# Even mixer: head norms inside the differential attention, out projection begun between its last items

### What is the reference?

```python
def even_mixer(h, w_in, conv_a, q_gain, k_gain, lam_vecs, subln, w_out, lam_init):
    proj = h @ w_in
    a_b, a_c, a_x, qd, kd, vd = jnp.split(proj, [...], axis=-1)
    y_a = a_b * causal_dwconv(a_c * a_x, conv_a)          # 512 features
    q = rmsnorm_2(qd.reshape(B, S, 4, 2, 64), q_gain)     # k likewise
    ...
    o = diff_attention(q[0], q[1], k[0], k[1], v, lam)    # 4 heads of 128
    o = rmsnorm_2(o, subln) * (1.0 - lam_init)            # one norm per head
    y_b = o.transpose(0, 2, 1, 3).reshape(B, S, 512)
    return jnp.concatenate([y_a, y_b], axis=-1) @ w_out
```

### What does the change do?

The last two projection slabs take two attention steps each (before: three and two), and the very last is computed in halves of its inputs, so that the first four operand tiles may be overwritten after its second quarter (`mixer_half`). The norms of heads 0, 1 and 2 are made while the attention goes on: squares in steps 7, 11 and 15 of ScalarE, sums in steps 8, 12 and 16 of TensorE (the first two into halves of score banks that these items leave unused), inverse roots in steps 8, 12, 16, scaling in steps 9, 13, 18. The operand tiles are cut in steps 15 to 18, in the order 0, 1, 4, 5, 2, 3, 6, 7, and tiles 0, 1, 4, 5 and 2 of the first out slab are computed between the last items; the last head's tile is filled by tiles of the second out slab. VectorE copies a finished head first in its step (`outs_first`), before maxima and probabilities. The split of one out slab and of the memory change places.

```diff
-DIFF_QUARTERS, DIFF_ENDS = spread_quarters([3, 3, 3, 3, 3, 2])
+DIFF_QUARTERS, DIFF_ENDS = spread_quarters([3, 3, 3, 3, 2, 2])
+DIFF_WEIGHTS = {i: d for i, d in DIFF_ENDS.items() if d < EVEN_SLABS - EVEN_FIRST - 1}
+DIFF_OPERANDS = [0, 1, 4, 5, 2, 3, 6, 7]
...
+            if c == AT_EVEN + EVEN_SLABS:
+                return 6
...
+        def head_sums():
+            return ps[:, 4:6, 256:512]
...
-            def quarter_features(c, q):
+            def quarter_features(c, q, halves_first=False):
...
-                j = q // 2
-                for k in range(KT // 2 * (q % 2), KT // 2 * (q % 2 + 1)):
+                j, upper = (q % 2, q // 2) if halves_first else (q // 2, q % 2)
+                for k in range(KT // 2 * upper, KT // 2 * (upper + 1)):
...
+                if q == 1 and halves_first:
+                    mm.then_inc(mixer_half, 1)
...
# TensorE
+                        if scored is not None:
+                            scored(i)
                         parts = score_parts(i, *items[i])
...
+            def out_tile(c, k, first=False, last=False):
+                pe.wait_ge(op_ready, n["op"] + DIFF_OPERANDS.index(k) + 1)
+                for j in range(2):
+                    o, w = acc(c, j), slice((j * KT + k) * P, (j * KT + k + 1) * P)
+                    mm_(o, w_hi[:, c % 4, w], op_hi[:, k, :], start=first, stop=False)
+                    mm_(o, w_hi[:, c % 4, w], op_lo[:, k, :], start=False, stop=False)
+                    mm = mm_(o, w_lo[:, c % 4, w], op_hi[:, k, :], start=False, stop=last)
+                if last:
+                    mm.then_inc(slab_done, 1)
+
+            def head_sum(h):
+                pe.wait_ge(sq_ready, n["sq"] + 1)
+                for j in range(2):
+                    mm = mm_(head_sums()[:, j, :], ones, sq[:, n["sq"] % 2, j * 256:(j + 1) * 256],
+                             start=True, stop=True, skip_group_check=True)
+                mm.then_inc(sq_summed, 1)
...
+            def diff_scored(i):
+                if i in (8, 12):
+                    head_sum(i // 4 - 2)
+                elif i in (10, 14):
+                    pe.wait_ge(rs_ready, n["job"])
+
             def diff_between(i):
-                for q in DIFF_QUARTERS.get(i, []):
-                    quarter_features(AT_EVEN + EVEN_FIRST + q // 4, q % 4)
+                if i < len(DIFF_ITEMS):
+                    for q in DIFF_QUARTERS.get(i, []):
+                        c = AT_EVEN + EVEN_FIRST + q // 4
+                        quarter_features(c, q % 4, c == out_slab - 1)
+                elif i == len(DIFF_ITEMS):
+                    sum_squares(1, ones, SEQ, 4)
+                    start_slab(out_slab)
+                    pe.wait_ge(e_ready, n["it"] + len(DIFF_ITEMS))
+                    out_tile(out_slab, 0, first=True)
+                    out_tile(out_slab, 1)
+                elif i == len(DIFF_ITEMS) + 1:
+                    out_tile(out_slab, 4)
+                    out_tile(out_slab, 5)
+                else:
+                    out_tile(out_slab, 2)
...
-            project(AT_EVEN + EVEN_SLABS, 4, memory=True)
+            out_tile(out_slab, 3)
+            out_tile(out_slab, 6)
+            sum_squares(1, ones, SEQ, 5)
+            start_slab(out_slab + 1)
+            pe.wait_ge(pt_copied, n["it"])
+            pe.wait_ge(tile_ready, TILES_DIFF + 4)
+            out_tile(out_slab + 1, 0, first=True)
+            out_tile(out_slab + 1, 1)
+            out_tile(out_slab + 1, 4)
+            out_tile(out_slab, 7, last=True)
+            for k in (5, 2, 3, 6, 7):
+                out_tile(out_slab + 1, k, last=(k == 7))
+            sum_rows(MEM)
+            project(out_slab, first=2)
...
# ScalarE
+            def head_rms():
+                inverse_rms(P, src=head_sums())
+            def last_rms():
+                inverse_rms(P, bank=4)
+            def memory_and_weights():
+                load_memory(0)
+                high(AT_EVEN + EVEN_SLABS + 2)
...
-                      c + EVEN_FIRST, DIFF_ENDS)
-            load_memory(0)
-            square_made(ev_q[:, 0, :])
-            for h in range(4):
-                if h < 3:
-                    square_made(ev_q[:, h + 1, :])
-                inverse_rms(P)
+                      c + EVEN_FIRST, DIFF_WEIGHTS,
+                      {8: head_rms, 12: head_rms, 16: last_rms, 17: memory_and_weights},
+                      {7: lambda: square_made(ev_q[:, 0, :]), 11: lambda: square_made(ev_q[:, 1, :]),
+                       15: lambda: square_made(ev_q[:, 2, :])})
+            square_made(ev_q[:, 3, :])
+            inverse_rms(P, bank=5)
+            memory_high(0)
             high(AT_EVEN + EVEN_SLABS + 3)
-            memory_high(0)
...
# VectorE
+                    if i >= 4 and outs_first:
+                        outs(i0 + i - 4, i - 4)
                     if i < N:
                         maxs(i0 + i, i)
                     if 1 <= i <= N:
                         probs(i0 + i - 1, i - 1)
-                    if i >= 4:
+                    if i >= 4 and not outs_first:
                         outs(i0 + i - 4, i - 4)
...
+            def scale_head(h):
+                apply(ev_q[:, h, :], ev_q[:, h, :], stat[:, 35:36])
+            def first_operands():
+                dve.wait_ge(mixer_half, 1)
+                for t in range(2):
+                    operand(t, ev_y[:, t, :])
+            def head_operands():
+                dve.wait_ge(slab_done, AT_EVEN + EVEN_SLABS)
+                for h in range(2):
+                    operand(4 + h, ev_q[:, h, :])
+            def gated_operands():
+                out_gate(1)
+                for t in range(2, 4):
+                    operand(t, ev_y[:, t, :])
+            def third_head():
+                scale_head(2)
+                operand(6, ev_q[:, 2, :])
...
-                      diff_out, c + EVEN_FIRST, diff_between, DIFF_ENDS)
-            for t in range(4):
-                operand(t, ev_y[:, t, :])
-            dve.wait_ge(tile_ready, TILES_DIFF + 4)
-            for h in range(4):
-                apply(tmp[:], ev_q[:, h, :], stat[:, 35:36])
-                operand(4 + h, tmp[:])
+                      diff_out, c + EVEN_FIRST, diff_between, DIFF_WEIGHTS,
+                      {9: lambda: scale_head(0), 13: lambda: scale_head(1), 14: lambda: scale_gated(1),
+                       15: first_operands, 16: head_operands, 17: gated_operands, 18: third_head},
+                      outs_first=True)
+            low(AT_EVEN + EVEN_SLABS + 2)
+            scale_head(3)
+            operand(7, ev_q[:, 3, :])
```

More of the change, by code:

```diff
@@ L335, in build @@
         gated_x = sem("gated_x")
+        mixer_half = sem("mixer_half")
         bias_ready = sem("bias_ready")
@@ L490, in to_features @@
             def to_features(c, off=0, hi=op_hi, lo=op_lo, kt=KT, cols=SEQ, wait=None, last=False,
-                            meanwhile=0, pieces=False):
+                            pieces=False):
                 if not pieces:
@@ L501, in to_features @@
                             start_slab(c)
-                    if meanwhile and 1 <= k <= meanwhile:
-                        sum_squares(1)
                     if wait is not None:
@@ L621, in mlp, with project @@
                 n["h"] += FT
[L623 to L628, removed]
+            def project(at, memory=False, first=0):
+                for d in range(first, DOWN):
+                    to_features(at + d, wait=(op_ready, n["op"]) if d == 0 else None, last=(d == DOWN - 1))
                     if memory and d == 1:
@@ L673, in eighth_positions, with attention @@
                     mm.then_inc(slab_done, 1)
-            def attention(slabs, items, score_parts, p_blocks, outputs, turn_banks, between):
+            def attention(slabs, items, score_parts, p_blocks, outputs, turn_banks, between, scored=None):
                 i0, N, T = n["it"], len(items), len(turn_banks)
@@ L917, in diff_out @@
                 mm.then_inc(pv_ready, 1)
-            def diff_between(i):
-                for q in DIFF_QUARTERS.get(i, []):
-                    quarter_features(AT_EVEN + EVEN_FIRST + q // 4, q % 4)
-            pe.wait_ge(bias_ready, 1)
-            attention(AT_EVEN + EVEN_FIRST, DIFF_ITEMS, diff_scores, diff_blocks, diff_out, [0], diff_between)
-            project(AT_EVEN + EVEN_SLABS, 4, memory=True)
+            out_slab = AT_EVEN + EVEN_SLABS
+            def out_tile(c, k, first=False, last=False):
[7 more added lines that the diff above has]
+                    mm.then_inc(slab_done, 1)
@@ new lines, in head_sum @@
+            def head_sum(h):
[4 more added lines that the diff above has]
+                mm.then_inc(sq_summed, 1)
+                n["sq"] += 1
+                n["job"] += 1
+            def diff_scored(i):
[3 more added lines that the diff above has]
+                    pe.wait_ge(rs_ready, n["job"])
@@ new lines, in _ @@
+            pe.wait_ge(bias_ready, 1)
```

(29 more changed lines are left out.)

### What did one profiled run look like?

One profiled execution on the slowest core, in us unless ns is written; L12 is line 12 of the kernel. 1 busy time (PEld: TensorE's weight loads), 2 busy tenths in 40 slices (PEclk: granted clock), 3 DMA queues, 4 the chain that ended last, 5 costly groups with the idle time before them and its releaser, 6 DMA issues.

```text
span 2643.0 us, 32136 instructions
## 1 busy us (share of the span) xinstructions
PE 2599.3 (98%) x12690; PEld 2134.4 (81%) x12690; DVE 1558.7 (59%) x1902; ACT 907.2 (34%) x1169; POOL 0.2 (0%) x4
## 2 busy tenths in 40 slices
PE   8999999889999999999999999999999999999999
PEld 6888887668888888877888888888887888888887
DVE  6444465676434358477655756566347656674745
ACT  4222243543212135434442423234136443432322
POOL 0000000000000000000000000000000000000000
PEclk9999999999999999999999999999999999999999
DMA  5222232103323222311322232323210132222222
GB/s 173 102 91 99 94 112 92 35 17 110 102 92 101 92 102 96 112 64 67 127 96 80 81 112 79 111 80 124 101 66 1 64 128 96 79 98 95 95 96 80
DMA packets 36596, 240.68 MB, mean 91 GB/s; under 512 B 3952, under 2 KB 6912, under 8 KB 8320
## 3 DMA queue, kind: packets, MB, share of 16 engines
q1 hardware_dynamic: 35008, 234.12, 25.8%
q10 hardware_dynamic: 1472, 4.94, 0.6%
HBM read 236.94 MB, written 2.10 MB: 90 GB/s over the span
## 4 chain that ended last, share of the span: by engine, by line
PE 92%; DVE 6%; ACT 1%; issue 1%; DMA 0%; SPq 0%; DVEq 0%; ACTq 0%
PE ps L508 24%; PE ps L510 24%; PE ps L509 24%; PE ps L1101 2%; PE ps L524 1%; PE ps L525 1%; PE ps L526 1%; PE ps L1048 1%; PE ps L1082 1%; PE ps L536 1%; PE ps L640 1%; PE ps L642 1%; PE ps L641 1%; PE ps L1113 1%; DVE w_lo L1778 1%
## 5 line engine op out<-in xcount | busy, mean ns | idle before, releaser
L508 PE MATMUL ps<-op_hi,w_hi 128*128 128x512 f32 x2112 | 833.2, 394 | 12.3 <-DVE op_lo L1692 8.9
L510 PE MATMUL ps<-op_hi,w_lo 128*128 128x512 f32 x2112 | 824.5, 390 | 0.0
L509 PE MATMUL ps<-op_lo,w_hi 128*128 128x512 f32 x2112 | 824.2, 390 | 0.0
L1160 ACT ACTIVATE w_hi<-w_raw 128x2048 fp32r<-128x2048 f32 x217 | 414.4, 1910 | 505.7 <-PE ps L510 344.7
L1778 DVE TENSOR_TENSOR w_lo<-w_raw,w_hi 128x2048 fp32r<-128x2048 f32 x217 | 497.1, 2292 | 52.2 <-ACT w_hi L1160 36.0
L508 PEld LDWEIGHTS ps<-op_hi,w_hi 128*128 128x128 f32 x2112 | 397.6, 188 | 101.4 <-issue 17.9
L509 PEld LDWEIGHTS ps<-op_lo,w_hi 128*128 128x128 f32 x2112 | 397.7, 188 | 86.1 <-issue 3.8
L510 PEld LDWEIGHTS ps<-op_hi,w_lo 128*128 128x128 f32 x2112 | 397.5, 188 | 83.2
L1743 DVE SCALAR_TENSOR_TENSOR x<-ps,x 128x512 f32<-128x512 f32 x134 | 92.6, 691 | 329.3 <-PE ps L510 311.6
L508 PE MATMUL ps<-h_hi,w_hi 128*128 128x512 f32 x692 | 274.1, 396 | 0.0
L510 PE MATMUL ps<-h_hi,w_lo 128*128 128x512 f32 x692 | 273.6, 395 | 0.0
(11 more groups left out here) (310 smaller groups left out, 3013.1 us busy)
## 6 DMA issues: line engine op xcount, KB each, us to landing
w_raw<-in_wstream_dram SPq DMA_DIRECT2D x217, 1024.0 KB, 4.9
w_raw<-in_wstream_dram SPq DMA_DIRECT2D x8, 256.0 KB, 7.6
x<-in_x_dram SPq DMA_DIRECT2D x4, 512.0 KB, 6.9
cr_m<-in_mem_dram ACTq DMA_DIRECT2D x2, 1024.0 KB, 4.7
out_dram<-x SPq DMA_DIRECT2D x3, 512.0 KB, 2.6
ev_s<-in_alibi_dram ACTq DMA_DIRECT2D x1, 1024.0 KB, 4.9
m_c<-in_rope_dram ACTq DMA_DIRECT2D x1, 704.0 KB, 4.2
pl_p<-in_p_dram ACTq DMA_DIRECT2D x1, 512.0 KB, 3.4
```

What stands on the lines that cost most here:

```text
L508: mm_(o, w_hi[:, c % 4, w], hi[:, k, 0:cols], start=(k == 0), stop=False)
L509: mm_(o, w_hi[:, c % 4, w], lo[:, k, 0:cols], start=False, stop=False)
L510: mm = mm_(o, w_lo[:, c % 4, w], hi[:, k, 0:cols], start=False, stop=(k == kt - 1))
L1160: f_(w_hi[:, c % 4, :], w_raw[:, c % 2, :], ACT.Copy).then_inc(w_hi_ready, 1)
```

### How fast was the old version?

| what | value |
|---|---|
| time, median of 3 runs | 2646.32 us (2642.56 to 2646.37) |
| profiled execution: time | 2644.92 us |
| profiled execution: span | 2643.0 us |
| busy share TensorE / VectorE / ScalarE | 98% / 59% / 34% |
| chain that ended last, share on TensorE | 92% |
| granted TensorE clock over the span | 0.996 |
| TensorE busy, 1120 to 1160 us / 1160 to 1210 / 1210 to 1237 / 1237 to 1275 | 40.00 / 47.73 / 22.61 / 38.00 us |
| VectorE busy in the same stretches | 26.11 / 36.31 / 21.28 / 24.81 us |
| VectorE idle before the maxima of item 11 | 2.54 us |
| VectorE: one operand cut in two parts / scaling of a head / copy of a head | 0.43 + 0.69 / 0.75 / 0.69 us |
| ScalarE: one square / logarithm / exponential of 128x512 | 0.61 / 0.69 / 0.63 us |
| VectorE: low part of one slab | 2.29 us |

### What was expected?

TensorE, busy for 98% of the span, was taken as the bound; 8.3 us of waits and slow clock less 0.9 us for new waits gave 7.4 us less, so 2639 us, range 2635 to 2644.

### Faster or slower?

The edit hardly moved the run time (-0.43%).

The kernel after the change takes 2634.28 us (median of 6 runs, 2631.49 to 2636.86), the kernel before 2645.95 us beside it (6 runs, 2642.56 to 2646.60). The ratio is 0.9957, 95% interval 0.9948 to 0.9967, which is 11.4 us less (8.7 to 13.8 us); the two medians lie 11.7 us apart. The profiled execution took 2633.68 us, its span is 2631.9 us instead of 2643.0.

A forecast was written before the change was run, and what follows sets the result against it.

The forecast's parts named there:

- At most 8.3 us can go: TensorE from 1120 to 1275 us: waits of 6.7 us plus 1.6 us of slow clock are all that can be saved.
- I take 0.3 us at each of three heads: Head sums on TensorE wait for ScalarE's squares, made behind a step's exponentials: 0.3 us each, 0.9 us off the gain.
- The first operands and the clock: Out projection's start: the 2.9 us operand wait and the slow clock (0.94 over 27 us, 1.6 us) should go.
- the credit to the out tiles put between the last items: Out tiles of 1.36 us fill TensorE's waits behind the last items, so waits of 2.9 and 0.9 us and slow clock go.
- Copies first in their step should free the 2.1 us: Two TensorE waits for VectorE's copies of finished heads, 2.1 us, go; VectorE stood idle 2.5 us before that step's maxima.
- The slack at the end: VectorE delivers each operand at least 1 us before its tile; the memory's row sum, due about 1 us later, adds nothing.
- That nothing later swallows the gain: After the changed stretch: the whole 7.4 us saving reaches the kernel time, with nothing later to swallow it.

### Why the prediction came out as it did

The prediction was 2639 us with a range of 2635 to 2644; the kernel took 2634.28 us. The direction was right, and so were the waits that it named as the source of the gain. The gain of 7.4 us was too low, because two of its steps failed: a ceiling of 8.3 us on what could go, and 0.9 us taken off for waits that did not come.

"The stretch" below is the time from the first bias matmuls of this attention to the row sum of the memory, which follows two complete slabs of the out projection; TensorE does the same work in it in both kernels.

**Main cause of the outcome.** TensorE waited seven times in this stretch and now never does, and its clock no longer falls: the stretch took 133.98 us before and takes 124.30 us, 9.7 us less, repeated at 124.26 us. The waits went because the first operands are cut earlier, out tiles fill the time between the last items, and VectorE copies a finished head first in its step. What was given back, term by term (where no experiment isolates a wait, as its idle time and 0.23 us, which is an estimate): the wait for the first operands of the out projection 2.9 us and the slow clock behind it 1.4 us; the two waits for copied heads 2.5 us; the two waits for copied turns at the end (0.23 and 0.89 us of idle) about 1.6 us, estimated; two waits for a bank (0.20 and 0.39 us of idle) about 1.0 us, the second of them estimated. That makes 9.4 of the 9.7 us; 0.3 us are not assigned. No part that was tried alone does it; the norms inside the loop were not tried alone. The head copies first in their step, put into the kernel before, took 1.1 us off the stretch (2.5 us won at the waits, 1.4 us lost again at a bank and to a longer slow clock). The first operands cut earlier, alone, took off 3.1 us. With everything but the out tiles between the last items, 5.8 us; with everything but the copies first, 6.3 us.

**"At most 8.3 us can go": the ceiling was too low.** This step failed. It added up idle times (6.7 us) and the slow clock (1.6 us), and the seven waits, with the slow clock behind the longest, were worth 9.4 us. A wait in a stream of matmuls costs more than the idle time that its row shows. Matmuls of 128x512 start 0.23 us apart and have a length of 0.39 us in the rows: the next starts while the last still runs. A wait takes away that overlap, 0.16 us, and the matmuls right behind it took 0.07 us longer in all (four matmuls of a head's sum 1.10 us behind a wait, 1.03 us without). With the squares put behind the exponentials, a wait of 1.30 us of idle time lengthened its step by 1.53 us and one of 0.47 us by 0.70 us; with the copies moved alone, waits of 1.09 and 0.97 us gave back 1.32 and 1.21 us. So 0.23 us came on top of each of these short waits, and some 1.4 us if it is the same for all six; the long wait of 2.88 us gave back 2.93, since there only 0.05 us of overlap was to be had: without the wait the first matmul of the out projection starts at 1228.82 us and the products before it end at 1228.87. The Trainium skill, TensorE: Matmul & The Clock Gate, in Step-by-step: what each phase is for, says that a stream hides the draining of one matmul under the filling of the next, while an isolated one can't; these traces agree, with 0.23 us from start to start beside 0.39 us of length.

**"I take 0.3 us at each of three heads": the subtraction was wrong.** This step failed by a misreading of the diff. The prediction took off 0.9 us because the sum of each finished head, a new stop for TensorE inside the attention, would wait for its square. It placed the squares of the finished heads behind a step's exponentials on ScalarE. The diff puts them ahead: the dictionary with the squares is the argument `ahead`, that with the inverse roots the argument `beside`. In the trace of the kernel after, head 1's square ends at 1191.0 us and TensorE takes it up at 1194.33 us: over 3 us of slack where none was assumed, and no wait at any of the three heads. The coupling itself is real and was even sized too low: with the squares moved behind the exponentials two sums waited, 1.30 and 0.47 us, and the stretch took 2.23 us more.

So of the 2.3 us between the forecast 7.4 us and the 9.7 us of the stretch, 0.9 us are this term, 1.1 us the ceiling, and 0.3 us are not assigned.

**The first operands and the clock.** That the wait for the first operands and the slow clock would go held: the wait of 2.88 us went, and with it the half clock. Six matmuls of the first tile took 2.70 us before, and 1.47 us in the kernel whose only difference was the earlier cuts; with the sum behind them that is 1.4 us, where the prediction had 1.6 from a clock of 0.94 over 27 us, a part of which was idle time. The prediction gave the credit to the out tiles put between the last items, and that was not so: with those tiles moved behind the last item the wait of 2.88 us stayed away, but two waits of 1.14 and 0.90 us for copied turns stood in its place, the second with half clock behind it, 3.9 us in all. The early cuts remove the long wait, the tiles the waits for the turns. The clock was 0.50 from 1233.3 to 1236 us and 1.00 from 1240 us on; the two levels are 1.2 and 2.4 GHz. The Trainium skill, TensorE: Matmul & The Clock Gate, Part 1: The HAM clock gate, describes that clock as a gate which is half closed by default and which activity opens; the rows agree, with 0.50 behind the wait and 1.00 once TensorE had worked on.

**The copies first.** "Copies first in their step should free the 2.1 us" held, and gave 2.5 us. Not foreseen was what hangs on them: with the copies put last in the otherwise full change the stretch took 3.4 us longer, 0.9 us of it because the sums of two heads then wait 0.20 us each for the squares.

**The slack at the end.** The prediction gave the operands at least 1 us of lead and the row sum of the memory about 1 us. No wait appeared. Seven of the eight operand tiles were ready 1.15 to 2.3 us before TensorE began them, but the last head's was cut at 1243.11 us for a start at 1243.72: 0.6 us, less than the prediction had. For the row sum VectorE added the last squares at 1249.87 us (timeline of VectorE in the kernel after):

```profile
1249.87 0.43 DVE L1792 TENSOR_TENSOR sums<-sums,cr_k 128x256 f32<-128x256 f32 x1
```

That ended at 1250.3 us, and TensorE began the sum at 1251.88 us: 1.6 us of lead.

**That nothing later swallows the gain.** This held: the next stage takes 33.95 us in both. The whole spans of the profiled pair differ by 11.1 us, and the times of all runs by 11.4 us (8.7 to 13.8). In the profiled pair, 1.4 us more stand ahead of the stretch and about 3.0 us less in the odd mixer, a later stage that the change leaves as it was, where the clock behind an old wait of 1.62 us fell in one execution and not in another: 0.91 and 1.00 over 40 us of the very same kernel. So the 9.7 us are the change, and whether the rest of the 11.4 us is more than chance stays open; a second series of the same kernel gave 9.8 us (6.1 to 13.5). With the 9.7 us alone the kernel would stand at 2636.3 us, inside the range of the prediction: the range was missed by this rest as well as by the two failed steps.

### What carries over to other kernels?

Price a wait of TensorE by the distance from the start of the matmul before it to the start of the second one behind it, less the same distance where there is no wait, and not by the idle time in its row: here that adds 0.23 us to short waits at full clock, and 0.27 us to the two waits of 0.3 us between 128x512 matmuls in the kernel with only the first cuts moved. Near the end of a pipelined loop the filling work runs out before the loop's own latencies do; work of the next stage can take its place if its operands are cut early, and each leaves a part behind without the other (3.1 us for the cuts alone, 5.8 us for the whole change without the tiles, 9.7 us with them). For differences of a few us in a long kernel, compare landmarks on TensorE around the change: whole times of the same kernel spread over 2 to 7 us, while the stretch repeated to 0.04 us.

### What was not expected of the hardware?

- A wait of 0.90 us on TensorE, shortly behind another of 1.14 us, was followed by a stretch at half clock (0.50 from 1231.3 to 1233.4 us), at a price of about 1.4 us. In the kernel before, waits of 0.23 and 0.89 us in the same place were followed by no slow clock (1.00 from 1226 to 1230.5 us); it fell only in the 2.88 us wait behind them (0.93 over 1230.5 to 1233.3, then 0.50).
- The same wait of 2.88 us cost 1.4 us of slow clock in the kernel before and about 2.4 us with only the head copies moved, where it came 1.4 us earlier in the span: the clock fell about 2.5 us into the wait in one and 1.2 us into it in the other, and TensorE then worked at half clock for 3.0 and 5.2 us; a wait of 1.62 us in the odd mixer cost 0, 1.4 or 3.0 us of clock in executions that do the same there. What decides between them no run here shows.
